# A gate block loaded ahead of the inverse's blocks and rounded first, the next block and the norm rows loaded later

**Profiler page.** One profiled execution on the slowest core, in us unless ns is written; L12 is line 12 of the kernel. 1 busy time (PEld: TensorE's weight loads), 2 busy tenths in 40 slices (PEclk: granted clock), 3 DMA queues, 4 the chain that ended last, 5 costly groups with the idle time before them and its releaser, 6 DMA issues.

```text
span 504.5 us, 9683 instructions; the slowest of 8 cores (497.0 to 504.5 us)
## 1 busy us (share of the span) xinstructions
PE 461.5 (91%) x4110; PEld 336.7 (67%) x4110; DVE 322.0 (64%) x511; ACT 283.9 (56%) x402; POOL 57.5 (11%) x52
## 2 busy tenths in 40 slices
PE   2999999999999999999539999999978999999995
PEld 1558677868676665667437778778764477777773
DVE  2997769798956689994112343444555669877742
ACT  5956755758576685453115565545435487666631
POOL 1010100010000000001002323333621000000000
PEclk9999899999999999999756999999999999999999
DMA  8900211131254790147750272862069999999601
GB/s 221 296 35 1 84 43 42 43 74 42 33 133 113 209 254 4 34 191 164 115 149 3 86 251 86 264 239 86 5 196 309 280 351 334 340 333 339 270 0 42
DMA packets 37885, 76.80 MB, mean 152 GB/s; under 512 B 28657, under 2 KB 28785, under 8 KB 33745
## 3 DMA queue, kind: packets, MB, share of 16 engines
q1 hardware_dynamic: 37842, 76.18, 49.6%
HBM read 71.59 MB, written 3.67 MB: 149 GB/s over the span
## 4 chain that ended last, share of the span: by engine, by line
PE 77%; DVE 9%; ACT 7%; issue 4%; DMA 1%; POOL 0%; SPq 0%; DVEq 0%; ACTq 0%
PE bank L1407 19%; PE bank L1998 9%; PE bank L1976 6%; PE bank L1849 4%; PE bank L1786 3%; PE bank L1981 3%; PE bank L1944 3%; DVE xs L435 2%; DVE xprod L433 2%; PE bank L1804 2%; PE bank L1801 2%; PE bank L1722 2%; PE bank L1507 2%; ACT kT L766 2%; PE bank L1447 2%
## 5 line engine op out<-in xcount | busy, mean ns | idle before, releaser
L1335 DVE TENSOR_TENSOR ff_lo<-ff,ff_hi 128x1024 fp32r<-128x1024 f32 x56 | 64.9, 1220 | 14.2 <-ACT ff_hi L935 14.2
L935 ACT ACTIVATE ff_hi<-ff 128x1024 fp32r<-128x1024 f32 x56 | 54.7, 1048 | 22.3 <-PE bank L1998 16.2
L1407 PE MATMUL bank<-u_hi,w_hi 128*128 128x512 f32 x144 | 59.0, 409 | 0.0
L1407 PE MATMUL bank<-u_hi,w_lo 128*128 128x512 f32 x144 | 57.5, 399 | 0.0
L1407 PE MATMUL bank<-u_lo,w_hi 128*128 128x512 f32 x144 | 57.4, 398 | 0.0
L604 POOL TENSOR_TENSOR wgate_lo<-wgate,wgate_hi 128x512 fp32r<-128x512 f32 x24 | 32.7, 1391 | 78.8 <-ACT wgate_hi L849 78.8
L1407 PEld LDWEIGHTS bank<-u_hi,w_hi 128*128 128x128 f32 x144 | 27.5, 191 | 8.5 <-issue 2.2
L1407 PEld LDWEIGHTS bank<-u_lo,w_hi 128*128 128x128 f32 x144 | 27.5, 191 | 6.5
L1407 PEld LDWEIGHTS bank<-u_hi,w_lo 128*128 128x128 f32 x144 | 27.4, 191 | 6.6 <-issue 0.5
L1271 DVE TENSOR_TENSOR grow<-bank,cst 64x256 f32<-64x256 f32 x30 | 12.6, 421 | 24.5 <-PE bank L1804 24.3
L670 ACT ACTIVATE za<-zs,omm 128x1024 f32<-128x1024 f32 x9 | 10.4, 1153 | 30.5 <-DVE zs L1055 30.5
(11 more groups left out here) (328 smaller groups left out, 1032.6 us busy)
## 6 DMA issues: line engine op xcount, KB each, us to landing
ff<-in_w_ff_up SPq DMA_DIRECT2D x8, 2048.0 KB, 15.2
ff<-in_w_ff_down SPq DMA_DIRECT2D x8, 2048.0 KB, 15.1
wgate<-in_w_gate SPq DMA_DIRECT2D x8, 1024.0 KB, 7.2
xT<-in_xT SPq DMA_DIRECT2D x8, 512.0 KB, 10.6
w_stage<-in_w_z SPq DMA_DIRECT2D x8, 512.0 KB, 3.4
wout<-in_w_out SPq DMA_DIRECT2D x2, 2048.0 KB, 16.8
own_slot<-in_w_own SPq DMA_DIRECT2D x3, 1024.0 KB, 5.8
wo_mla<-in_w_o_mla SPq DMA_DIRECT2D x1, 2048.0 KB, 8.6
```

Source lines behind the costliest of these rows:

```text
L935: nc.scalar.activation(ff_hi[n % FF_HIS][:, piece], ff[n % FF_SLOTS][:, piece], ACT.Copy).then_inc(s_wh, 1)
L1335: nc.vector.tensor_tensor(ff_lo[n % FF_SLOTS][:, piece], ff[n % FF_SLOTS][:, piece], ff_hi[n % FF_HIS][:, piece].bitcast(F32), ALU.subtrac ...
L1407: ins = mm(ps[2 * b + g], st[b][:, k, :], mv[:, k, t], start=(k == 0 and m == 0), stop=(k == KD - 1 and m == 2))
```

**Timings so far.**

| what | value |
|---|---|
| median of 3 runs | 507.09 us (506.6 to 508.87) |
| the profiled execution's own time | 506.28 us |
| its span on the slowest core (5) | 504.5 us |
| spans of the other cores | 497.0 to 502.9 us |
| TensorE busy, VectorE busy, ScalarE busy | 91%, 64%, 56% of the span |
| granted TensorE clock on core 5, 250 to 270 us | 0.50 of full speed |
| longest "issue" wait within `second_blocks`, cores 5, 0, 3, 7 | 9.54, 4.35, 3.23, 4.60 us |
| the same product as L1786's first pass (3.68 us), second pass | 1.64 us |
| start of the transposes of `natural_a(0)` on core 5 | 248.51 us |

**Task.**

```python
u = rms_norm(h, norm_mix)
z_rwkv, c_q, c_kv, k_rope, gate_a, gate_b = split(u @ w_in)
y_a = rwkv7_branch(...)        # state recurrence, group norm with ln_w and ln_b, output product w_o_rwkv
y_b = mla_branch(...)          # softmax attention, output product w_o_mla
merged = sigmoid(gate_a) * y_a + sigmoid(gate_b) * y_b
h = h + merged @ w_out
h = h + square(relu(rms_norm(h, norm_ffn) @ w_ff_up)) @ w_ff_down
return rms_norm(h, norm_final)
```

**Change tried.** SyncE waits for the end of the attention (`s_pv`) and issues gate block 0 ahead of the last reload of inverse blocks (`load_blocks(0)`). Gate block 1 and the norm rows `lnw`, `lnb` are issued only after both sets of second block products (`s_gm[1]` at 2). ScalarE rounds gate block 0 right after `uown_hi`, ahead of `natural_v(0)`, instead of after `natural_kb(0, 1)`; VectorE makes its part of the remainder before it evacuates the MLA branch.

```diff
@@ -520,21 +520,23 @@
                 load_blocks(1, s_x22l)
                 for m in range(2):
                     sp.dma_start(xall[CH * m:CH * m + BL, SYS:2 * SYS, BL:CH], x_dram[SYS:2 * SYS, m, 1].rearrange("n s t -> s n t")).then_inc(s_x22l, 16)
+                sp.wait_ge(s_pv, RC)
+                sp.dma_start(wgate[0][:], a["w_gate"][0]).then_inc(s_gw[0], 16)
                 sp.wait_ge(s_q1, INVERSE_ZEROED)
                 load_blocks(0, s_x11l)
-                sp.wait_ge(s_ev, EV["qT"] + 1)
-                sp.dma_start(lnw[:], a["ln_w"].partition_broadcast(P)).then_inc(s_ln, 16)
-                sp.dma_start(lnb[:], a["ln_b"].partition_broadcast(P)).then_inc(s_ln, 16)
-                sp.wait_ge(s_pv, RC)
+                sp.wait_ge(s_gm[1], 2)
 
                 def load_ff(n):
                     kind, nb = FF_ORDER[n]
                     sp.dma_start(ff[n % FF_SLOTS][:], a["w_ff_" + kind][nb].rearrange("p (j n) -> p j n", j=FF_PIECES)).then_inc(s_ff[n % FF_SLOTS], 16)
 
-                for n in range(2 * GATES):
+                for n in range(1, 2 * GATES):
                     if n >= GATE_SLOTS:
                         sp.wait_ge(s_gh, n - 1)
                     sp.dma_start(wgate[n % GATE_SLOTS][:], a["w_gate"][n]).then_inc(s_gw[n % GATE_SLOTS], 16)
+                    if n == 1:
+                        sp.dma_start(lnw[:], a["ln_w"].partition_broadcast(P)).then_inc(s_ln, 16)
+                        sp.dma_start(lnb[:], a["ln_b"].partition_broadcast(P)).then_inc(s_ln, 16)
                     if n == 3:
                         sp.wait_ge(s_wo, 16)
                         sp.dma_start(wo[:], a["w_o_rwkv"]).then_inc(s_wo, 16)
@@ -894,6 +896,7 @@
 
                 act.wait_ge(s_pv, RC)
                 nc.scalar.activation(uown_hi[:], uown[:, :, 1:OWN + 1], ACT.Copy).then_inc(s_wh, 1)
+                round_gate(0)
                 natural_v(0)
                 evac_g()
                 natural_a(0)
@@ -902,7 +905,6 @@
                 natural_kb(0, 0)
                 evac_blocks(1)
                 natural_kb(0, 1)
-                round_gate(0)
                 evac_pq(0)
                 natural_v(1)
                 natural_a(1)
@@ -1230,9 +1232,16 @@
                         nc.vector.tensor_tensor(lak[:, i % 2, e:NH:2, :], ps[(6, 5)[e]][:, 0:RC * CH].rearrange("p (c t) -> p c t", t=CH),
                                                 const("strict").unsqueeze(1).to_broadcast([P, RC, CH]), ALU.mult).then_inc(s_lk, 1)
 
+                def lo_gate(n):
+
+                    dve.wait_ge(s_wh, NZ + 1 + G_PIECES * n + 1)
+                    nc.vector.tensor_tensor(wgate_lo[n % GATE_SLOTS][:, 0, :], wgate[n % GATE_SLOTS][:, 0, :], wgate_hi[0][:].bitcast(F32),
+                                            ALU.subtract).then_inc(s_wl, 1)
+
                 mask_lak(0)
                 dve.wait_ge(s_wh, NZ + 1)
                 nc.vector.tensor_tensor(uown_lo[:, :, 1:OWN + 1], uown[:, :, 1:OWN + 1], uown_hi[:].bitcast(F32), ALU.subtract)
+                lo_gate(0)
                 dve.wait_ge(s_br, 1)
                 nc.vector.tensor_copy(y_mla[:], two(0)).then_inc(s_on, 1)
                 dve.wait_ge(s_gm[0], 2)
@@ -1244,13 +1253,6 @@
                         nc.vector.tensor_copy(xall[CH:CH + BL, 16 * b:16 * b + 16, BL:CH],
                                               ps[SECOND_BANKS[half][part]][CH:CH + BL, :].rearrange("p (n t) -> p n t", t=BL)).then_inc(s_ged[1], 1)
 
-                def lo_gate(n):
-
-                    dve.wait_ge(s_wh, NZ + 1 + G_PIECES * n + 1)
-                    nc.vector.tensor_tensor(wgate_lo[n % GATE_SLOTS][:, 0, :], wgate[n % GATE_SLOTS][:, 0, :], wgate_hi[0][:].bitcast(F32),
-                                            ALU.subtract).then_inc(s_wl, 1)
-
-                lo_gate(0)
 
                 def evac_pq(i):
```

**Estimate beforehand.** TensorE's stream of tiny block products, and idle time no engine releases, was taken as the bound. On the slowest core, 5 to 7 us saved and 2 to 4 lost gave some 3.5 net: 503.6 us, range 499.5 to 507.8.

**Effect.** Change in run time: -0.59%.

| | before | after |
|---|---|---|
| median of 12 runs | 508.19 us (506.18 to 510.4) | 505.16 us (502.93 to 507.02) |
| ratio to before, 95% interval | | 0.9941 [0.9922, 0.9960] |
| mean span of the eight cores, profiled execution | 500.95 us | 497.79 us |
| slowest core, profiled execution | core 5, 504.5 us | core 0, 502.7 us |

The kernel became 0.6% faster, about 3.0 us. In some executions the cores of a die show a lower granted clock and the time is 2% or more longer; every ratio here is of executions without that.

The account below looks back on a forecast made before the run.

Parts of the forecast that it names:

- Reading the long stall as fetches behind data: Second block products, core 5: the 9.54 us TensorE wait was read as instruction fetches queued behind a 2.5 MB load burst.
- The size of what that stall gives back: Second block products: taking 1.5 MB out of the burst saves 5 us or more on core 5, 2 to 3 us elsewhere.
- The higher clock, up to 2 us in the loop's first product: Loop's first product: less idling may keep the granted clock up, saving up to 2 us of 3.68 us.
- The first stall growing by 1 to 2 us: First block products: the 3.03 us wait may grow by 1 to 2 us behind the early first gate block.
- The transposes losing 1 to 3 us to ScalarE's rounding: Transposes needing the values: ScalarE rounds the gate block before evacuating the values, so they lose 1 to 3 us.
- The rounding gaining nothing in itself: ScalarE's gate block rounding, 2.18 us: moving it gains nothing itself, as TensorE is busy beside it.
- The two losses: Transposes losing 1 to 3 us to ScalarE's rounding, and the first block products' wait growing by 1 to 2 us.

**Why the prediction was right, and where it missed.**

The change moves a 1 MB gate block ahead of the last reload of the inverse's blocks, and takes the second gate block and the norm rows, 1.5 MB, from under TensorE's two sets of 32x32 block products to behind them. The forecast was 503.6 us from 507.09 us, 3.5 us saved; measured were 508.19 to 505.16 us over 12 runs each, ratio 0.9941 [0.9922, 0.9960], so 3.0 us saved.

**The main cause.** TensorE stood still in these products because its code came late, and it came late while weights moved. The records of transfers have TensorE's code in transfers of 16,384 bytes, marked as instructions. On core 5 (us from the span's start; these transfers, and the end of TensorE's "issue" wait, the idle time for which the profile shows no releaser):

```
         code transfer        wait ends
before   243.94 to 245.52     247.09
         256.82 to 258.25     259.74
after    245.64 to 247.39     249.02
         250.10 to 251.00     252.39
```

Each wait ends 1.4 to 1.6 us behind the end of such a transfer, and on all cores, before and after, 1.2 to 1.7 us behind it. The transfer itself takes 0.9 to 1.8 us either way; what differs is when it starts. On core 5 it started 9.7 us after TensorE's resumption at 247.09 us before, and 1.1 us after the one at 249.02 us with the change; on the eight cores 4.0 to 9.7 us before and 1.1 to 1.7 us after. The wait in the first half of the second block products fell with it, from 5.00 to 0.58 us in the mean.

That the waits go with the count of instructions was shown by making 32 of the first block products, 64 matmul records, once more: the second wait moved 64 records ahead in the program's order on all eight cores, to 128 matmul records and as many weight loads behind the first. The Trainium skill's page "Advanced Engine Details and Errata", section "ISA Cache", has lines of 16 KB, or 256 instructions. This case's trace agrees: 256 TensorE instructions lie between two waits, and the transfers have 16,384 bytes.

That the 1.5 MB matter was shown by two runs. With them put back behind the early gate block, and everything else of the change kept, the ratio to the kernel before was 1.0020 [1.0000, 1.0041]: the gain was gone. With only the rounding put back to its late place it was 0.9962 [0.9941, 0.9983], and the stage from the MLA output product to the loop's second `pq_products` took 43.23 us in the mean of the cores, against 45.85 us before and 43.10 us with the whole change: the gain stayed. With the 1.5 MB back the code transfers started 2.1 to 5.1 us after the resumption, and the waits for code took 1.8 us of the 3.19 us that the stage lost; 0.87 us more were transposes that waited for ScalarE, which got its gate block later. Where the code transfer was held up isn't shown.

**Reading the long stall as fetches behind data** was right, by the records and runs above.

**The size of what that stall gives back** was set too low: 5 us or more on the slowest core and 2 to 3 us elsewhere were forecast. The wait in the first half of the second block products fell by 9.28 us on that core, from 9.54 to 0.26 us, and by 3.2 to 4.9 us on each of the other seven (from 3.23 to 4.88 us before to at most 1.13 us after).

**The higher clock, up to 2 us in the loop's first product, did not come there.** This step failed. The product took 3.29 us before and 3.38 us after in the mean of the cores, and on core 5 3.68 and 3.33 us. The 1.64 us that stand beside it in the table of the kernel before are 30 of its 32 matmul records; all 32 took 1.96 us on core 4 before the change, at full clock, so that 1.7 us, not 2, was the most to be had. The clock falls in the first block products already, and there TensorE idles longer than before. In stretches of core 5 (us, then PE, PEld, DVE, ACT and POOL busy, and behind them the granted clock, the DMA share and GB/s), before and after the change:

```profile
245.00:247.00 2.00, 0.00 (x0) 0.00 (x0) 0.00 (x0) 0.00 (x0) 0.00 (x0) 1.00 0.90 97
247.00:249.00 2.00, 1.91 (x95) 1.85 (x96) 0.37 (x1) 0.00 (x0) 0.29 (x1) 0.52 0.85 108
...
265.00:267.00 2.00, 2.00 (x124) 1.77 (x123) 0.00 (x0) 0.60 (x1) 0.00 (x0) 0.50 0.04 8
```

```profile
247.00:249.00 2.00, 0.00 (x0) 0.00 (x0) 1.82 (x2) 2.00 (x5) 0.00 (x0) 0.68 0.86 124
249.00:251.00 2.00, 1.98 (x95) 1.92 (x96) 0.45 (x2) 1.37 (x3) 0.36 (x1) 0.50 0.10 14
...
257.00:259.00 2.00, 0.74 (x88) 0.63 (x75) 0.00 (x0) 0.21 (x1) 0.00 (x0) 1.00 0.00 0
...
261.00:263.00 2.00, 2.00 (x23) 2.00 (x25) 0.00 (x0) 0.12 (x1) 0.00 (x0) 0.59 0.84 336
```

In both the clock goes from full to half (the 1.2 GHz level) during or just behind the first code wait. With the change it is back at full on core 5 by 255 us, where it had stayed at half before; from 240 to 275 us the granted clock rose from 0.61 to 0.85 on that core and from 0.72 to 0.77 in the mean of the eight. But TensorE idled again, busy for 0.74 us of the 2 us from 257 us, and the clock fell again just behind the start of the loop's first product at 260.97 us. What the full clock gave back went in part into the next wait for code. The second half of the second block products on core 5, before and after (start us, us, operation, count, idle time before it):

```profile
265.23 1.91 PE L1746 MATMUL bank<-xall,x11g 32*32 32x32 f32 x122
267.72 0.32 PE L1746 MATMUL bank<-xall,x11g 32*32 32x32 f32 x6 [0.57 <-issue]
```

```profile
256.51 1.24 PE L1748 MATMUL bank<-xall,x11g 32*32 32x32 f32 x122
259.27 0.26 PE L1748 MATMUL bank<-xall,x11g 32*32 32x32 f32 x6 [1.52 <-issue]
```

The same 122 records took 0.67 us less, and the wait behind them 0.95 us more. On the five cores whose clock was at full there with the change, that wait was 1.52 to 2.90 us, on the three at half 0.30 to 0.85 us.

**The first stall growing by 1 to 2 us** behind the early gate block was right: 3.75 to 5.52 us in the mean, 1.8 us. With the rounding late and that block moved behind the block products as well, the wait fell from 5.64 to 3.33 us, but then the loop waited for the block, and the stretch from its first product to its first growth product took 12.09 us in place of 7.11 us; ratio 1.0004 [0.9972, 1.0036]. So the early block costs some 2.3 us here and saves some 5 us in the loop.

**The transposes losing 1 to 3 us to ScalarE's rounding** was right in mechanism and too large: the transposes of `natural_a` waited 1.53 and 1.26 us on two cores and not at all on six, because TensorE was held by its own code in the same time. The two losses had been added, and they overlap.

**The rounding gaining nothing in itself** fits: with late rounding and the loads of the change, the stage kept 2.62 us of its gain of 2.75 us. A small share of it in the time isn't excluded.

**The sum.** In the mean of the cores the stage lost 2.20 us up to the end of the first block products (1.8 us of wait for code, 0.35 us of wait for ScalarE), gained 4.84 us in the second block products (4.40 us of it wait for code in both halves) and 0.10 us in the loop's first pass: 2.75 us. The mean span fell by 3.16 us and the time by 3.0 us. The span of core 5, for which the forecast added up 3.5 us net, fell by 10.0 us; but the time is that of the slowest of eight cores, the other seven waited less before, and in the profiled execution after the change the slowest was core 0, whose output product began at 239.08 us while the others began at 233.41 to 236.46 us, before this stage. The forecast's own terms do not give its net either: losses of 1 to 3 and 1 to 2 us make 2 to 5 us and not 2 to 4, and 5 to 7 us less 2 to 4 us has its middle at 3 us. So the mechanism was right, and that 3.5 us came so close to 3.0 us is in part luck: for core 5 the saving was set too low and the loss too high, and the core that set the time after the change was another.

**What to carry to other kernels.**

Where hundreds of tiny products follow each other, look for "issue" waits that recur at the same count of instructions, and keep bulk loads out of that stretch: a load that nothing waits for can still hold up the code. Before adding up two losses on different engines, see whether they pass in the same time. And place a load by both ends: the block that the next stage needs first is worth its price in this one.

**What the runs showed of the hardware that was not expected.**

With almost no other transfers, TensorE still ran these products at the pace of its code. With no weights under the block products, code transfers on core 1 started at 247.60, 251.19 and 254.83 us, some 3.6 us apart. The 128 or so matmul records between two waits kept TensorE busy for 3.1 to 3.4 us there, and waits of 0.2 to 1.0 us stayed. With the whole change, where core 5 had its full clock, the next such records took 2.0 us, and TensorE then waited 1.52 us: there a faster clock ran into the pace of the code.

The Trainium skill's page "DMA: Bandwidth & Descriptors", section "Queues, rings and completion order", says that each DMA engine takes turns between its queues packet by packet. If that were all, code on a queue of its own would wait for about a packet of data. In the kernel before, the code transfer on core 5 started 9.7 us after TensorE's resumption, against 1.1 us with the change, and no packet of data that started from 246 to 260 us took longer than 1.5 us; so something more than the turn of one packet held it, and the measurement decides. What it was isn't shown.
